# Two reorderings of small matrix products in the mixing stage of a hybrid decoder trunk

## The diff under test

The loop over the two heads of a tile (`r`) moves inside the loop over the blocks of keys (`s0`), so the products of the two heads alternate block by block instead of all blocks of one head going first. For jobs 5, 6 and 7, and for the products of the last rows, there is one block and the order stays. In the attention's output the four small products, one for each head, move behind the eight large ones; `o_mm` is raised, as before, at the small products of heads 1 and 3.

```diff
--- before.py
+++ after.py
@@ -1567,22 +1567,27 @@
                         for a in range(2):
                             for ch in range(2):
                                 o, g = ch * P, 2 * ch + a
-                                for r in range(2):
-                                    if j < MASKED:
-                                        for s0 in range(0, P, 32):
+                                if j < MASKED:
+                                    bs, hf = 32, 32
+                                elif j < JOBS - 2:
+                                    bs = 2 * BASE << (j - 1)
+                                    hf = bs // 2
+                                else:
+                                    bs = hf = P
+                                for s0 in range(0, P, bs):
+
+                                    for r in range(2):
+                                        if j < MASKED:
                                             sl = slice(o + s0, o + s0 + 32)
                                             last = score(s0, 32, r, 32 * g, a, sl, sl)
-                                    elif j < JOBS - 2:
-                                        bs = 2 * BASE << (j - 1)
-                                        hf = bs // 2
-                                        for s0 in range(0, P, bs):
+                                        elif j < JOBS - 2:
                                             mid_ = o + s0 + hf
                                             last = score(s0, hf, r, hf * g, a, slice(mid_ - hf, mid_),
                                                          slice(mid_, mid_ + hf))
-                                    elif j == JOBS - 2 and ch == 0:
-                                        last = score(0, P, r, P * a, a, slice(0, P), slice(P, 2 * P))
-                                    elif j == JOBS - 1:
-                                        last = score(0, P, r, TAIL * g, a, slice(o, o + P), slice(2 * P, T))
+                                        elif j == JOBS - 2 and ch == 0:
+                                            last = score(0, P, r, P * a, a, slice(0, P), slice(P, 2 * P))
+                                        elif j == JOBS - 1:
+                                            last = score(0, P, r, TAIL * g, a, slice(o, o + P), slice(2 * P, T))
                             if j < TAILED:
 
                                 for r in range(2):
@@ -1638,8 +1643,11 @@
                         o = ps[:, 4 + hh]
                         pe.matmul(o[:, 0:T], vv[:, 0], s_all[:, 0, hh, :], start=True, stop=False)
                         pe.matmul(o[:, P:T], vv[:, 1], s_all[:, 1, hh, 0:P + TAIL], start=False, stop=False)
+                    for hh in range(HEADS):
+
                         rows_ = slice(32 * hh, 32 * hh + 32)
-                        last = pe.matmul(o[:, 2 * P:T], v_tok[rows_, 2, 0:P], s_last[rows_, hh % 2], start=False, stop=True)
+                        last = pe.matmul(ps[:, 4 + hh, 2 * P:T], v_tok[rows_, 2, 0:P], s_last[rows_, hh % 2],
+                                         start=False, stop=True)
                         if hh % 2:
                             last.then_inc(o_mm, 1)
                     wait_out("cu")
```

## The computation

```python
def step(S, inp):
    qi, ki, vi, gi = inp
    b = jnp.cumsum(gi, axis=2)
    inter = jnp.einsum('bhtd,bhde->bhte', qi * jnp.exp(b), S)
    diff = b[:, :, :, None, :] - b[:, :, None, :, :]
    decay = jnp.exp(jnp.where(causal[:, :, None], diff, -jnp.inf))
    scores = jnp.einsum('bhtd,bhsd,bhtsd->bhts', qi, ki, decay)
    intra = jnp.einsum('bhts,bhse->bhte', scores, vi)
    b_last = b[:, :, -1:, :]
    S = S * jnp.exp(b_last[:, :, 0, :])[..., None] + jnp.einsum(
        'bhsd,bhse->bhde', ki * jnp.exp(b_last - b), vi)
    return S, inter + intra
o = o * lax.rsqrt(jnp.mean(o * o, axis=-1, keepdims=True) + EPS)
```

## Where the time went without the edit

| | |
|---|---|
| time, median of three runs | 1041.42 us |
| the profiled execution: its time, its span | 1041.88 us, 1039.9 us |
| busy: TensorE / its weight loads / VectorE / ScalarE / GpSimd | 99% / 95% / 58% / 47% / 26% |
| DMA | 172.10 MB, mean 166 GB/s |
| granted TensorE clock, mean | 0.998 of full speed |
| score products (L1565), both layers | 704 records, median 193 ns each |
| large attention products (L1639, L1640) | 16 and 16 records, median 392 ns for L1639 |
| small attention products (L1642) | 16 records, median 268 ns |

### One profiled run, no edit

The page is one execution under the profiler, slowest core; times in us unless marked ns, Lnnn a source line. Parts: engine busy times, 40 slices in busy tenths (PEclk is TensorE's granted clock), DMA queues, the critical chain, the costliest instruction groups (busy, mean ns, idle before and its releaser), DMA issues.

```text
span 1039.9 us, 21161 instructions
## 1 busy us (share of the span) xinstructions
PE 1026.1 (99%) x8890; PEld 990.7 (95%) x8890; DVE 604.0 (58%) x578; ACT 490.1 (47%) x540; POOL 270.9 (26%) x183
## 2 busy tenths in 40 slices
PE   8999999999999999999999999999999999999997
PEld 7999999989999999999989999999899989999886
DVE  5745454388967654444376545543889676555452
ACT  5534443456545633444455443434565565444331
POOL 0333330122502333330113333301234023433300
PEclk9999999999999999999999999999999999999999
DMA  8955435645326555435746553356353357565621
GB/s 256 298 167 185 142 111 184 226 123 163 124 83 201 180 184 168 160 111 170 231 133 205 187 174 126 119 192 213 121 163 123 110 175 231 173 191 190 200 87 41
DMA packets 162322, 172.10 MB, mean 166 GB/s; under 512 B 8620, under 2 KB 149192, under 8 KB 162264
## 3 DMA queue, kind: packets, MB, share of 16 engines
q1 hardware_dynamic: 161816, 170.92, 51.9%
q10 hardware_dynamic: 448, 0.34, 0.1%
HBM read 170.18 MB, written 1.05 MB: 165 GB/s over the span
## 4 chain that ended last, share of the span: by engine, by line
PE 96%; SPq 2%; DMA 1%; DVE 1%; issue 0%; ACT 0%; DVEq 0%
PE ps L1244 24%; PE ps L1245 24%; PE ps L1246 24%; PE ps L1276 2%; PE ps L1261 2%; PE ps L1277 2%; PE ps L1359 2%; PE ps L1376 2%; PE ps L1426 2%; PE ps L1424 2%; PE ps L1425 2%; PE ps L1377 2%; PE ps L1565 1%; PE ps L1453 1%; DMA raw<-in_ffn_wu 1%; PE ps L1303 1%
## 5 line engine op out<-in xcount | busy, mean ns | idle before, releaser
L748 DVE TENSOR_TENSOR w_lo<-raw,w_hi 128x2048 fp32r<-128x2048 f32 (+3 forms) x175 | 382.8, 2190 | 298.2 <-ACT w_hi L496 297.8
L1244 PE MATMUL ps<-x_hi,w_hi 128*128 128x272 f32 (+1 forms) x1568 | 450.7, 287 | 2.3 <-ACT r_pre L564 2.3
L1245 PE MATMUL ps<-x_lo,w_hi 128*128 128x272 f32 (+1 forms) x1568 | 450.7, 287 | 0.0
L1246 PE MATMUL ps<-x_hi,w_lo 128*128 128x272 f32 (+1 forms) x1568 | 449.8, 287 | 0.0
L496 ACT ACTIVATE w_hi<-raw 128x2048 fp32r<-128x2048 f32 (+3 forms) x175 | 313.0, 1791 | 216.7 <-PE ps L1246 159.3
L1244 PEld LDWEIGHTS ps<-x_hi,w_hi 128*128 128x128 f32 x1568 | 296.2, 189 | 4.1 <-DVE w_lo L748 2.4
L1245 PEld LDWEIGHTS ps<-x_lo,w_hi 128*128 128x128 f32 x1568 | 295.7, 189 | 0.1
L1246 PEld LDWEIGHTS ps<-x_hi,w_lo 128*128 128x128 f32 x1568 | 295.5, 188 | 0.0
L1164 POOL TENSOR_TENSOR up<-gate,up 128x544 f32<-128x544 f32 (+1 forms) x44 | 59.5, 1353 | 318.3 <-ACT gate L574 318.3
L1167 POOL TENSOR_TENSOR hid_lo<-up,hid_hi 128x544 f32 (+3 forms) x44 | 122.9, 2792 | 45.9 <-ACT hid_hi L578 45.9
L574 ACT ACTIVATE gate<-gate 128x544 f32<-128x544 f32 (+1 forms) x44 | 28.7, 653 | 199.2 <-DVE gate L906 199.2
(11 more groups left out here) (198 smaller groups left out, 1125.6 us busy)
## 6 DMA issues: line engine op xcount, KB each, us to landing
raw<-in_ffn_wg SPq DMA_DIRECT2D x87, 512.0 KB, 4.0
raw<-in_ffn_wu SPq DMA_DIRECT2D x87, 512.0 KB, 4.9
raw<-in_ffn_wd SPq DMA_DIRECT2D x72, 384.0 KB, 3.2
raw<-in_w_in SPq DMA_DIRECT2D x40, 512.0 KB, 4.7
raw<-in_ffn_wd SPq DMA_DIRECT2D x20, 512.0 KB, 4.7
raw<-in_w_out SPq DMA_DIRECT2D x16, 512.0 KB, 4.5
raw<-in_ffn_wd SPq DMA_DIRECT2D x28, 256.0 KB, 3.2
x_tok<-in_x SPq DMA_DIRECT2D x4, 256.0 KB, 4.8
```

Of the source, the lines that this page charges most:

```text
L748: v_.tensor_tensor(w_lo[:, slot, 0:n], raw[:, slot, 0:n], f32(w_hi[:, slot, 0:n]), ALU.subtract)\
L1244: pe.matmul(out_, wh, xh, start=first, stop=False)
L1245: pe.matmul(out_, wh, xl, start=False, stop=False)
L1246: return pe.matmul(out_, wl, xh, start=False, stop=last)
```

## Measured

The kernel needs nearly the same time, 0.38% less.

The kernel with the change took 1036.77 us, the median of five runs (1036.21 to 1038.76); the kernel before, in the same comparison, 1042.19 us (1039.37 to 1044.13). The ratio is 0.9962, 95% interval 0.995 to 0.9974. The span of the profiled execution went from 1039.9 us to 1036.9 us, 3.0 us less.

The account below looks back on a forecast made before the run. The prediction took TensorE to bound the kernel; 0.66 us from round trips and 0.6 us from overlap made 1.2 us a layer, 2.4 us in two, scores nothing: 1041.4 - 2.4 = 1039.0 us, range 1035.5 to 1042.5.

Parts of the forecast that it names:

- TensorE bounds the kernel: Whole kernel: 96% of the chain of waits is TensorE's own work, so time leaving its mixing-stage stream leaves the end.
- the squares of the first two heads: Attention output: these squares start later, but half of g1 lies between them and their sums, so nothing waits.
- Three of four round trips between 128 and 32 rows go: Attention output: about 0.10 us lost going to 32 rows and 0.12 us coming back; 3 x 0.22 = 0.66 us saved a layer.
- The four small products take about 0.7 us together: Attention output: reading different row quarters, they partly overlap, between 0.32 and 1.28 us, estimated 0.7, saving 0.6 us more a layer.
- The order of the scores does nothing: Scores, jobs with several blocks per tile: 312 records a layer change order, with no gain expected.
- a rate of issue: Scores: job 0's 72 records take 0.77 us, 10.7 ns each, far below one product's latency, so taken as issue rate.
- two heads on the same output columns holding one another up: Scores, strongest opposite case: 20 ns a record costs 5.8 us over both layers, net 3.4 us, giving 1044.8 us.
- the alternation of the two row halves: Scores, possible gain: if alternating helped, halving the record cost would bring 3.3 us over both layers.

## Review

### Why the prediction came out right, and what it had wrong

**The main cause.** The gain is that of the attention's output. With its four small products moved behind the eight large ones, and the scores left in their old order, the kernel took 1038.1 us against 1040.53 us, ratio 0.9968 (0.9955 to 0.998); the full change had 0.9962 (0.995 to 0.9974). In the trace the stretch from the first large product to the next projection fell by 1.53 us in each of the two layers (4.77 us to 3.24 us in layer 0): 3.06 us, and the profiled spans differ by 3.0 us. This is where it comes off, in layer 0, as the sum over the four heads of the distance from one start to the next:

| us | head by head | small ones behind, each on rows of its own | small ones behind, all on rows 0 to 31 |
|---|---|---|---|
| first large product | 2.16 | 1.84 | 1.83 |
| second large product | 1.33 | 1.06 | 1.07 |
| small product | 1.28 | 0.34 | 0.99 |
| together | 4.77 | 3.24 | 3.89 |

Bringing the small products together gives 0.88 us of the 1.53 us, and letting them overlap on rows of their own the other 0.65 us. The forecast was 2.4 us less and 1039.0 us, with a range of 1035.5 to 1042.5 us; the time was 1036.77 us.

**TensorE bounds the kernel, so what leaves its stream leaves the end.** Right. Its share of the chain of waits was and is 96%, and 3.06 us taken out of two short stretches came off the span almost exactly. Nothing gave it back: the squares of the first two heads did start 1.0 us later, but all were done 1.96 us before TensorE came to sum them.

**Three of four round trips between 128 and 32 rows go, 0.66 us a layer.** The size was nearly right: 0.27 us ahead of the small products and 0.32 us in the large products behind them, 0.59 us. The reason was half right. The prediction took the 0.10 us ahead of the small product for going to 32 rows, and the 0.12 us that the next large product takes longer for coming back. Ahead, that holds: with the small product made to read all 128 rows, head by head, the distance from the large product to it fell from 0.33 us to 0.24 us, and its weight load again ran 0.12 us ahead. The Trainium skill, "TensorEngine Tiling (Array Packing)", section "Key Properties", has it that a change of tiling mode drains the engine; this trace agrees, with about 0.10 us and a weight load that starts no earlier than its product. Behind, it failed: with no change of rows at all, the large product behind the small one still took 0.55 us, against 0.46 us behind a long product and 0.57 us in the kernel before. Its weight load started 0.02 us ahead of it and not 0.12 us. That sixteen columns are over too soon to cover this load is the reading of these rows; no run changed the number of columns. The way back is paid elsewhere, inside the small product's own 0.32 us, which fell to 0.14 us on all 128 rows: behind its second record the next weight load started after 0.18 us with the change of rows and after 0.09 us without. Moving the small products together takes away both, since only one change back and one long product behind a short one are left.

**The four small products take about 0.7 us together.** This is the term that was mis-sized. They take 0.34 us, hardly more than the 0.32 us of one, so 0.94 us a layer came off here and not 0.6. The overlap is real and hangs on the rows: with all four on rows 0 to 31 they took 0.99 us, the stretch 3.89 us. The same section of the Trainium skill states that tiles of the array load weights and multiply independently of each other; this is borne out by 0.34 against 0.99 us. The prediction took an estimate from between its two bounds, 0.32 us for a full overlap and 1.28 us, four times one, for none. The measured value stood at the lower bound. On one quarter of the rows, where they take turns, it is 0.99 us and not 1.28 us; some 0.27 us of that difference, by an estimate from the 0.18 us and 0.09 us above, are three ways back to 128 rows that go whatever the overlap.

**The order of the scores does nothing.** Right: with only the order of the score products changed the ratio was 1.0008 (0.9997 to 1.0018), and job 0 took 0.77 us in either order. The reason given was partly wrong. The prediction saw that both orders use all eight places of the array (head and block of keys) before one comes again, but took the 10.7 ns of a record for a rate of issue. With two products on the same place in a row, 72 records took 0.87 us, 12.1 ns each, so an order can cost something. That it cost nothing here because each place comes again after the same number of products fits this, but is argued and not shown by itself. Whether 10.7 ns is a limit of issue, or of something else, is not settled by these runs. Neither other possibility occurred: two heads on the same output columns holding one another up at 20 ns a record, or the alternation of the two row halves making the scores faster.

**What is left over.** The medians of the comparison differ by 5.4 us and the traces by 3.06 us. The ratio that 3.06 us make, 1 - 3.06/1042.19 = 0.9971, lies within the measured interval; in the other comparison the kernel before had a median of 1040.53 us over 17 runs, lower than the 1042.19 us over five. From the 1041.4 us that the forecast started at, 3.06 us lead to 1038.4 us, and the profiled execution took 1038.76 us. So of the 2.2 us between the forecast and the median, the terms above account for 0.66 us (3.06 - 2.4), and the rest is in no row. The two parts measured by themselves, 0.9968 and 1.0008, make 0.9976, a little above the interval of the full change; whether the two together gain something more is not settled by these runs.

### What to carry to other kernels

Between long products on the full array, do not place a short product on fewer rows once per item: gather the short ones, each on rows of its own, and the whole group costs what one did (0.34 us for four, 0.32 us for one). Price such a product by the distances between starts, ahead of it, on it and behind it, since it loses time in all three places. Before two loops over small tiles are swapped, count after how many products the same place of the array comes again: in the one case here where that number stayed, the swap did nothing.

### What the runs showed of the hardware that was not expected

- Four products of 32 rows each, 16 columns long, on four quarters of the rows and into four banks took 0.34 us, and 0.99 us on one quarter.
- A small product on all 128 rows was cheaper among large ones than one on 32 rows: 0.93 us a head against 1.22 us. It summed the last keys of all heads there, so a kernel that wants one head alone would have to hold zeros in the other rows. Its weight load took about the same time, a median of 190 ns against 182 ns. The Trainium skill, "TensorE: Matmul & The Clock Gate", section "LDWEIGHTS (loading the stationary operand)", says that a load's time goes by its columns and not by its rows, which these two numbers bear out.
- Two score products in a row on the same place of the array cost only 1.4 ns a record more than on different places (12.1 against 10.7 ns).
